# Scaling and turning the second layer's rows: normalised rows and transposes for a diagonal product, a new order of the first key units, and queries taken from the stage buffer

**Trace summary.** The page is one execution under the profiler, slowest core; times in us unless marked ns, Lnnn a source line. Parts: engine busy times, 40 slices in busy tenths (PEclk is TensorE's granted clock), DMA queues, the critical chain, the costliest instruction groups (busy, mean ns, idle before and its releaser), DMA issues.

```text
span 2224.4 us, 33576 instructions
## 1 busy us (share of the span) xinstructions
PE 2189.0 (98%) x12532; PEld 1862.2 (84%) x12532; DVE 1099.3 (49%) x1874; ACT 877.6 (39%) x1665; POOL 315.8 (14%) x476
## 2 busy tenths in 40 slices
PE   8999999999999999999999999999999999999998
PEld 7788888888888998888888888888888888988887
DVE  5658888888745463224422222244444444653223
ACT  5543332333455352223322222456565654542221
POOL 1621212211101000001100000113131312010000
PEclk9999999999999999999999999999999999999999
DMA  7724434444644334223333333444444445554224
GB/s 267 244 79 110 113 106 110 124 103 118 229 138 141 107 110 170 76 76 127 129 100 99 114 99 105 131 141 133 136 145 136 133 136 183 170 164 170 76 76 151
DMA packets 177398, 293.38 MB, mean 132 GB/s; under 512 B 25476, under 2 KB 105008, under 8 KB 174000
## 3 DMA queue, kind: packets, MB, share of 16 engines
q1 hardware_dynamic: 133872, 164.57, 24.3%
q0 software_dynamic: 24448, 87.68, 12.8%
q10 hardware_dynamic: 19008, 40.18, 5.3%
HBM read 243.75 MB, written 48.61 MB: 131 GB/s over the span
## 4 chain that ended last, share of the span: by engine, by line
PE 80%; DVE 11%; issue 3%; ACT 2%; DMA 2%; POOL 1%; DVEq 0%; ACTq 0%; SPq 0%; POOLq 0%
PE PS L1502 11%; PE PS L1504 11%; PE PS L1503 11%; PE PS L208 10%; PE PS L209 9%; PE PS L210 9%; DVE WL L190 2%; PE PS L1464 2%; PE PS L1466 2%; PE PS L1465 2%; PE PS L822 1%; DVE FA L653 1%; DVE FA L649 1%; DVE FA L644 1%; DVE FA L646 1%
## 5 line engine op out<-in xcount | busy, mean ns | idle before, releaser
L190 DVE SCALAR_TENSOR_TENSOR WL<-RAW,vec,WH 128x256 fp32r<-128x256 f32 (+1 forms) x608 | 281.3, 523 | 496.9 <-ACT WH L176 492.4
L208 PE MATMUL PS<-XH,WH 128*128 128x512 f32 (+1 forms) x1408 | 522.4, 371 | 1.2 <-DVE EST L2222 1.2
L209 PE MATMUL PS<-XL,WH 128*128 128x512 f32 (+1 forms) x1408 | 511.1, 363 | 0.0
L210 PE MATMUL PS<-XH,WL 128*128 128x512 f32 (+1 forms) x1408 | 510.4, 363 | 0.0
L1502 PE MATMUL PS<-WH,XH 128*128 128x512 f32 x1168 | 456.4, 391 | 4.2 <-DVE WL L185 3.1
L1503 PE MATMUL PS<-WL,XH 128*128 128x512 f32 x1168 | 455.2, 390 | 0.0
L1504 PE MATMUL PS<-WH,XL 128*128 128x512 f32 x1168 | 455.1, 390 | 0.0
L176 ACT ACTIVATE WH<-RAW,vec 128x256 fp32r<-128x256 f32 (+1 forms) x608 | 281.6, 533 | 338.6 <-DMA RAW<-in_w_kv_dram 173.0
L185 DVE TENSOR_TENSOR WL<-RAW,WH 128x1024 fp32r<-128x1024 f32 (+1 forms) x120 | 144.0, 1205 | 321.9 <-ACT WH L172 321.4
L210 PEld LDWEIGHTS PS<-XH,WL 128*128 128x128 f32 x1408 | 264.3, 188 | 38.0
L208 PEld LDWEIGHTS PS<-XH,WH 128*128 128x128 f32 x1408 | 264.9, 188 | 35.1 <-issue 1.8
(11 more groups left out here) (315 smaller groups left out, 2314.6 us busy)
## 6 DMA issues: line engine op xcount, KB each, us to landing
RAW<-in_w_in_a_dram SPq DMA_DIRECT2D x64, 512.0 KB, 4.1
RAW<-in_w_in_b_dram SPq DMA_DIRECT2D x64, 512.0 KB, 3.9
RAW<-in_w_kv_dram SPq DMA_DIRECT2D x48, 512.0 KB, 3.8
RAW<-in_w_out_a_dram SPq DMA_DIRECT2D x32, 512.0 KB, 3.8
RAW<-in_w_out_b_dram SPq DMA_DIRECT2D x32, 512.0 KB, 3.7
scratch_in_a<-EST ACTq DMA_DIRECT2D x32, 320.0 KB, 4.2
RAW<-in_w_glu_dram SPq DMA_DIRECT2D x24, 384.0 KB, 3.2
scratch_in_b<-EST ACTq DMA_DIRECT2D x26, 320.0 KB, 3.5
```

Source lines behind the costliest of these rows:

```text
L190: ins = eng.scalar_tensor_tensor(out=wview(WL, slot, ph)[:, kt, :], in0=wview(RAW, slot, ph)[:, kt, :], scalar=vec[:, g:g + 1], in1=wview( ...
L208: pe.matmul(acc, wh, xh, start=first, stop=False)
L209: pe.matmul(acc, wh, xl, start=False, stop=False)
L210: return pe.matmul(acc, wl, xh, start=False, stop=last)
```

**Starting point.**

| what | value |
|---|---|
| median of three runs | 2226.1 us (2224.71 to 2226.29) |
| the profiled execution's own time | 2226.11 us |
| its span in the profile | 2224.4 us |
| PE busy | 2189.0 us (98%) |
| PEld busy | 1862.2 us (84%) |
| DVE busy | 1099.3 us (49%) |
| ACT busy | 877.6 us (39%) |
| POOL busy | 315.8 us (14%) |
| PE busy, 1029.90 to 1042.00 us | 10.41 of 12.10 us |
| PE busy, 1042.00 to 1051.20 us | 9.20 of 9.20 us |
| PE busy, 1051.20 to 1064.60 us | 12.83 of 13.40 us (DVE 11.11) |
| PE busy, 1064.60 to 1079.10 us | 14.50 of 14.50 us |

**Task.**

```python
def layer_a(x, ...):
    ...
    out = jnp.concatenate([a_out, m_out], axis=-1) @ w_out
    return x + rms_norm(out, g_post), h_last

def shared_kv(x, g_kv, w_kv):                 # keys and values, once, from layer a's output
    kv = rms_norm(x, g_kv) @ w_kv
    ...

def layer_b(x, k_all, v_all, ...):
    hn = rms_norm(x, g_pre)
    q, gate, mq, mg = _split_proj(hn @ w_in)
    o = stick_breaking_attention(q, k_all, v_all, q_offset)
    ...
```

**Change tried.** Three things change. First, VectorE scales each finished row tile by its inverse root into the residual's buffer (`RES`), and TensorE transposes that with the identity; before, VectorE scaled the identity (`DIAGS`) and TensorE multiplied the row by it. A tile is turned three tiles behind out_a's products where it was two, and the fifth row tile's residual is loaded once tile 0 is turned. Second, the first key units are taken in another order, with the fourth unit's halves split earlier. Third, `QR` is loaded from `EST` itself.

```diff
-            for m in range(2):
-                pool.wait_ge(s_st["in_b"][m], 16)
-            pool.dma_start(QR[:], scr["in_b"][0:2].rearrange("k p n -> p k n")).then_inc(s_q, 16)
+            pool.wait_ge(s_ev["in_b"], 4)
+            pool.dma_start(QR[:], EST[:]).then_inc(s_q, 16)
...
-                    ins = pe.matmul(PS[:, x1_bank(t, kg), j * P:(j + 1) * P], OUTROW[:, t, kt * P:(kt + 1) * P], DIAGS[:, t % 2, :],
-                                    start=True, stop=True, skip_group_check=True)
+                    ins = pe.transpose(PS[:, x1_bank(t, kg), j * P:(j + 1) * P], RES[t % NRES][:, kt * P:(kt + 1) * P], ident[:])
...
             def x1_between(t):
-                if t >= 2:
-                    turn_x1(pe, t - 2)
+                if t >= 3:
+                    turn_x1(pe, t - 3)
...
             last_chunk(phases["out_a"], x1_between)
-            turn_x1(pe, 3)
+            turn_x1(pe, 2)
...
-            kv_unit(0, (0, 1, 2))
-            kv_unit(1, (0, 1, 2))
-            kv_unit(0, (3,))
-            kv_unit(1, (3,))
+            for tiles in ((0, 1), (2,), (3,)):
+                for k in range(2 if 0 in tiles else 3):
+                    kv_unit(k, tiles)
+                if 0 in tiles:
+                    turn_x1(pe, 3)
+                if 2 in tiles:
+                    kv_unit(2, (0, 1))
             turn_x1(pe, NT - 1)
-            kv_unit(2, (0, 1, 2, 3))
+            kv_unit(3, (0, 1))
             for k in range(3):
-                kv_unit(k, (4,))
-            for k in range(3, ph.upc):
+                kv_unit(k, (NT - 1,))
+            kv_unit(3, (2, 3, 4))
+            for k in range(4, ph.upc):
                 kv_unit(k, None)
...   (ScalarE)
             out_square(0, 3, 0)
+            out_square(0, 3, 1)
             x1_squared(0)
-            out_square(0, 3, 1)
             out_square(0, 3, 2)
             x1_squared(1)
+            out_square(0, 3, 3)
+            x1_squared(2)
             turned_high(act, 7)
-            x1_squared(2)
-            out_square(0, 3, 3)
-            turned_high(act, 8)
             x1_squared(3)
             out_square(0, 3, 4)
             next_unit(0)
+            turned_high(act, 8)
+            next_unit(1)
             turned_high(act, 9)
-            next_unit(1)
+            next_unit(2)
+            turned_high(act, 10)
             x1_squared(4)
-            turned_high(act, 10)
+            next_unit(3)
+            turned_high(act, 11)
...   (VectorE)
-            def diagonal(t):
+            def normalised(t):
 
                 dve.wait_ge(s_rsx, t + 1)
-                if t >= 2:
-                    dve.wait_ge(s_xt, 28 + 4 * (t - 1))
-                dve.tensor_scalar(DIAGS[:, t % 2, :], ident[:], rstd[:, 10 + t:11 + t], None, ALU.mult).then_inc(s_dg, 1)
+                dve.tensor_scalar(RES[t % NRES], OUTROW[:, t, :], rstd[:, 10 + t:11 + t], None, ALU.mult).then_inc(s_dg, 1)
...
             out_row(0, 3, 1)
-            diagonal(0)
             residual(0, 1)
+            normalised(0)
             out_row(0, 3, 2)
             residual(0, 2)
-            diagonal(1)
-            turned_low(dve, 7)
+            normalised(1)
             out_row(0, 3, 3)
             residual(0, 3)
-            diagonal(2)
+            normalised(2)
+            turned_low(dve, 7)
+            out_row(0, 3, 4)
+            next_unit(0)
             turned_low(dve, 8)
-            out_row(0, 3, 4)
-            diagonal(3)
-            next_unit(0)
+            next_unit(1)
+            normalised(3)
             turned_low(dve, 9)
             residual(0, 4)
-            next_unit(1)
+            next_unit(2)
             turned_low(dve, 10)
-            diagonal(4)
+            normalised(4)
+            next_unit(3)
+            turned_low(dve, 11)
...   (GpSimd)
-                if t + NRES < NT:
-                    pool.dma_start(RES[t], x_rows(t + NRES)).then_inc(s_resd[t], 16)
 
             out_root(0, 0)
+            out_root(0, 1)
             x1_root(0)
-            out_root(0, 1)
             out_root(0, 2)
             x1_root(1)
+            out_root(0, 3)
             x1_root(2)
-            out_root(0, 3)
             x1_root(3)
+            pool.wait_ge(s_xt, 32)
+            pool.dma_start(RES[0], x_rows(NRES)).then_inc(s_resd[0], 16)
             out_root(0, 4)
             x1_root(4)
```

More of the change, by code:

```diff
@@ L232, in build @@
         ROW, JUNK, ROW_ = place([(2, D), (D,), (2, D)])
-        OUTROW, GB, JUNK2, ss4, RES_, RES4, DIAGS = place([(NT, D), (D,), (RW,), (2, NT, 4), (D,), (D,), (2, P)], at=2 * D)
+        OUTROW, GB, JUNK2, ss4, RES_, RES4 = place([(NT, D), (D,), (RW,), (2, NT, 4), (D,), (D,)], at=2 * D)
         XROW5, = place([(D,)], at=FN - D)
@@ L1935, in _, with kv_chunk @@
             next_unit(0)
+            turned_high(act, 8)
+            next_unit(1)
             turned_high(act, 9)
-            next_unit(1)
+            next_unit(2)
+            turned_high(act, 10)
             x1_squared(4)
-            turned_high(act, 10)
+            next_unit(3)
+            turned_high(act, 11)
             ph = phases["kv"]
-            def kv_chunk(n, name, col, last_turned=False):
-                for k in range(ph.upc):
+            def kv_chunk(n, name, col, begun=0):
+                for k in range(begun, ph.upc):
                     ahead(split_high, act, ph, ph.upc * n + ph.first + k, k)
-                    if last_turned and k == 1:
-                        turned_high(act, 11)
                 for t in range(NT):
@@ L1957, in kv_chunk @@
                     act.dma_start(dst[:, ds(col, RW)], KV_STAGE[:, t, :]).then_inc(s_kvst[t], 16)
-            kv_chunk(0, "k", 0, last_turned=True)
+            kv_chunk(0, "k", 0, begun=2)
             with act.Fori(1, 3) as i:
@@ L2160, in _ @@
             out_row(0, 3, 1)
-            diagonal(0)
             residual(0, 1)
+            normalised(0)
             out_row(0, 3, 2)
             residual(0, 2)
-            diagonal(1)
-            turned_low(dve, 7)
+            normalised(1)
             out_row(0, 3, 3)
             residual(0, 3)
-            diagonal(2)
+            normalised(2)
+            turned_low(dve, 7)
+            out_row(0, 3, 4)
+            next_unit(0)
             turned_low(dve, 8)
-            out_row(0, 3, 4)
-            diagonal(3)
-            next_unit(0)
+            next_unit(1)
+            normalised(3)
             turned_low(dve, 9)
             residual(0, 4)
-            next_unit(1)
+            next_unit(2)
             turned_low(dve, 10)
-            diagonal(4)
+            normalised(4)
+            next_unit(3)
+            turned_low(dve, 11)
             ph = phases["kv"]
-            for k in range(ph.upc):
+            for k in range(2, ph.upc):
                 ahead(split_low, dve, ph, ph.first + k, k)
-                if k == 1:
-                    turned_low(dve, 11)
             with dve.Fori(1, 5) as i:
```

**After the run.** Run time stayed within half a per cent, down by 0.31%.

The changed kernel takes 2218.81 us (median of 18 runs: 17 of 2217.13 to 2223.58 us, and one of 4418.15 us that is left out of the ratio and stays unexplained) against 2225.86 us for the kernel before, timed beside it in 18 runs: a ratio of 0.9969, 95% interval 0.9963 to 0.9976, or 7.05 us less. The profiled execution took 2218.32 us.

The account below looks back on a forecast made before the run. TensorE was taken as the limit where the change acts. From 2226.1 us, about 6 us off for turning and key units and 2.4 off for the first scores gave 2217.7 us, within 2213.5 to 2222.

Parts of the forecast that it names:

- the first term: End of layer 1's output projection and first key units: 9 - 5 + 2.3, about 6 us faster.
- the second: First attention scores: TensorE's 2.45 us wait for the padded queries goes entirely, counted as 2.4 us in the sum.
- Passes: Turning row tiles: 16 passes replace 32, a tile falls from about 3.7 to 1.9 us, five tiles save about 9.
- The waits of the second and third turn: Turning: TensorE waits about 2 and 3 us for tile 0's low-half copies, behind three residuals and scalings; before, 1.69 and 0.57.
- The reordered units: First key units, after the turns' waits: their new order should fill the remaining TensorE gaps; no separate size given.
- The first scores: First attention scores: TensorE waits 2.45 us for padded queries whose load is issued late; the whole wait goes.
- The load: Ahead of the first attention scores: queries loaded straight from the stage, without waiting for the store, come some 5 us earlier.
- the row scaling: VectorE, turning: scaling a whole row takes 1.44 us where the diagonal took about 0.3, five times.

**Why the time came near the forecast, and two of its terms did not.**

The change made the kernel 7.05 us faster (ratio 0.9969, interval 0.9963 to 0.9976), and it has two causes of like size. Loading the queries from the stage buffer took away TensorE's 2.45 us wait ahead of the first scores and the half clock behind it, 4.30 us between fixed points of the two profiles. Turning by transposes needs half the passes, of which longer waits and a slow clock left 2.57 us there. Which of the two is the larger in a typical execution is not shown: other executions of the new turning gained 4.23 and 4.29 us, and by the medians the kernel before with only the new load gained 2.75 us, the changed kernel with the old load 2.9, with intervals of some 4 us each.

The forecast was 2217.7 us against 2218.81 measured, but it gave 6 us to the turning and 2.45 to the queries. The total came near by luck, as the first term was too large by 1.7 to 3.4 us and the second too small by 1.85.

- **Passes.** That a transpose with the identity is one pass where the product with a diagonal is two, some 9 us over five tiles, held: an undisturbed turn falls from 3.73 to 1.91 us.
- **The waits of the second and third turn, forecast at 2 and 3 us.** This is the step that failed first. The trace has 4.03 and 0.73. The low halves that the second turn needs do stand behind the third tile's scaling, as the forecast had it; but it named only VectorE's steps in that queue and no waits between them, while the trace has some 0.95 us ahead of the residual sums of the first four tiles and 0.73 us ahead of the scalings of the first three, all for GpSimd's inverse roots. The third turn's wait is short only because the second turn, at half clock, ran into it. With TensorE kept busy by extra transposes in those places, the clock stayed up, and the turns began 4.1 and 2.25 us after TensorE's last work of use, 6.4 us in all where the forecast had 5. Counted from ScalarE's first squaring they began as late as without the extra transposes (23.4 and 27.8 us with them, 23.5 and 27.9 without), so VectorE's copies set these starts, whatever TensorE's clock.
- **TensorE's speed behind a wait.** The forecast had no term for it, in either place. After the 4.03 us wait the granted clock was 0.50 and two turns took 3.65 us each; with the wait filled it stayed at 1.00 and they took 2.29. That execution was 1.66 us faster through the stage of the turning and the key units. The cost is not the same in every execution: with the old load of the stored queries put back, the clock was up again before the third turn, and the same turns lost next to nothing to it. So the stage gained 2.57 us in the changed kernel's profile, but 4.23 with the wait filled and 4.29 with the old load; the medians do not tell these apart.
- **The reordered units, forecast to fill the rest.** With the products with the diagonal put back in the new order, that stage took 0.12 us less than before, and the kernel 2221.54 us. So the order alone gave nothing in the trace. What the turning gained came from the passes, and less than half of the saved 9 us was left: with two passes TensorE was still busy while VectorE caught up (one wait of 1.99 us), with one pass it stood waiting for it (4.03 and 0.73 us).
- **The first scores, 2.45 us.** The mechanism was right and its size too small. The wait vanished, and with it the half clock behind it, for which the sum had no term: the stretch of the scores went from 4.74 us at a mean granted clock of 0.64 to 3.05 us at 1.00. The new load alone in the kernel before gained 4.29 us in the trace (by the median 2222.55 us against 2225.3), and taking it out of the changed kernel brought back a wait of 2.51 us and 4.81 us of scores.
- **The load, forecast to bring the queries some 5 us earlier.** From the last copy into the stage to ScalarE's copy of the loaded queries is 10.2 us before (1432.88 - 1422.66) and 6.95 after (1426.09 - 1419.14): 3.3 us. That was still enough, with 0.8 us to spare before the scores at 1427.29.

The Trainium skill, "TensorE: Matmul & The Clock Gate", Part 1, says of the array's clock that "the default state is throttled, and activity releases the throttle", with 1.2 and 2.4 GHz as its two levels. This case's traces agree: 0.50 behind the 4.03 and the 2.45 us waits, 1.00 where the wait was filled. By the Trainium skill, "VectorE: DVE Perf Modes", the perf-mode tier table, a fp32 tensor_scalar of 2048 elements in SBUF takes 1227 ns; the trace has 1.29 us for the row scaling, where the forecast used 1.44.

**What to carry to other kernels.**

Read a wait of the busiest engine together with the granted clock behind it: a 2.45 us wait cost 4.3 us, and its removal returned all of it. Look the clock up in the trace, as the length of a wait does not tell it (a 2.92 us wait elsewhere cost none). When work is taken off the busiest engine, lay out again every engine that feeds it, including the short waits between the feeders (here 0.95 and 0.73 us in each of the first tiles), since the saved time is only kept where the next input is already there. Where two parts of a change act in different stretches, count each stretch from fixed points in both traces, as a right total may hide two wrong terms.

**What the runs showed of the hardware that was not expected.**

- TensorE's granted clock fell to 0.50 behind waits of 2.45, 2.51, 3.32, 4.03 and 4.06 us. It stayed at 1.00 behind waits of 1.69 and 1.99 us, but also behind 2.56 us (at 85.8 us in the changed kernel with the old load) and 2.92 us (early in the kernel with the extra transposes, first line below), so the length of a wait alone does not decide it. How long it stayed low behind nearly equal waits differed: after 4.03 us the third turn was still slow (3.65 us), after 4.06 us it took 2.20.

```profile
56.62 0.50 PE L1501 MATMUL PS<-WH,XH 128*128 128x512 f32 x1 [2.92 <-ACT WH L172]
...
56.60:62.00 5.40, 5.38 (x23) 4.26 (x24) 4.93 (x11) 4.94 (x7) 0.26 (x2) 1.00 0.50 193
```

- The first small step of GpSimd's inverse root took 0.18 to 0.19 us where VectorE was idle or copying turned blocks, and 1.78 to 1.79 us in the three cases where it began during VectorE's residual sum (2.35 us), each time ending 0.05 us after that sum. Had neither step of the root been held, it would have ended before the sum did (an estimate from these rows: 1041.93 + 0.19 + 0.08 + 0.56 = 1042.8 against 1043.67), and the 0.73 us wait ahead of the scaling would be gone. No run tried another order of the two.
- The load of the queries from on-chip memory was not quicker than that from the store: from GpSimd's issue to ScalarE's first use 6.0 us (1420.05 to 1426.09) against 4.3 (1428.57 to 1432.88). It gained by starting earlier. Now it runs beside the store of the same stage; whether that slows it was not tried.
